# Retention between the halves of the gate jobs, context attention inside the projection

**Profiler page.** One profiled execution on the slowest core, in us unless ns is written; L12 is line 12 of the kernel. 1 busy time (PEld: TensorE's weight loads), 2 busy tenths in 40 slices (PEclk: granted clock), 3 DMA queues, 4 the chain that ended last, 5 costly groups with the idle time before them and its releaser, 6 DMA issues.

```text
span 1887.9 us, 32045 instructions
## 1 busy us (share of the span) xinstructions
PE 1738.1 (92%) x11810; PEld 1575.3 (83%) x11810; DVE 976.4 (52%) x1462; ACT 550.6 (29%) x984; POOL 162.4 (9%) x128
## 2 busy tenths in 40 slices
PE   4999886999999999999979988788999999999997
PEld 3878774459999999999978878543899999999996
DVE  4533245656764366346552423466576635653665
ACT  2411212523432133123342121243253313321331
POOL 0010001640000000000001000136000000000000
PEclk8999995999999999999989999779999999999997
DMA  8443500002323322322234361000213222222222
GB/s 305 164 135 135 179 1 1 1 23 68 112 71 130 111 67 76 126 67 61 73 100 139 130 210 36 1 1 1 68 46 89 67 89 67 67 90 67 67 67 67
DMA packets 168430, 159.21 MB, mean 84 GB/s; under 512 B 10244, under 2 KB 154108, under 8 KB 168188
## 3 DMA queue, kind: packets, MB, share of 16 engines
q1 hardware_dynamic: 166012, 149.32, 25.0%
q0 software_dynamic: 2304, 8.39, 1.3%
HBM read 154.54 MB, written 3.15 MB: 84 GB/s over the span
## 4 chain that ended last, share of the span: by engine, by line
issue 68%; PE 25%; DVE 4%; POOL 3%; ACT 1%; POOLq 0%; ACTq 0%; DVEq 0%
PE psum L528 24%; POOL rstd L2088 1%; POOL q_rs L2088 1%; DVE r_bc L1821 1%; DVE mx L1802 1%; DVE y_t L2045 0%; DVE act_hi L1825 0%; POOL p_sum L2080 0%; DVE rows L2049 0%; PE psum L982 0%; ACT qq L1352 0%; DVE o_raw L1824 0%; POOL act_lo L2062 0%; ACT pt L1365 0%; PE psum L951 0%
## 5 line engine op out<-in xcount | busy, mean ns | idle before, releaser
L528 PE MATMUL psum<-act_hi,w_hi 128*128 128x320 f32 x2048 | 494.3, 313 | 11.1 <-DVE act_lo L1535 8.7
L528 PE MATMUL psum<-act_lo,w_hi 128*128 128x320 f32 x2048 | 490.0, 310 | 0.0
L528 PE MATMUL psum<-act_hi,w_lo 128*128 128x320 f32 x2048 | 489.6, 310 | 0.0
L528 PEld LDWEIGHTS psum<-act_hi,w_hi 128*128 128x128 f32 x2048 | 349.2, 189 | 19.3 <-issue 17.2
L528 PEld LDWEIGHTS psum<-act_lo,w_hi 128*128 128x128 f32 x2048 | 350.1, 189 | 0.0
L528 PEld LDWEIGHTS psum<-act_hi,w_lo 128*128 128x128 f32 x2048 | 350.0, 189 | 0.0
L1514 DVE TENSOR_TENSOR w_lo<-w_stage,w_hi 128x1024 fp32r<-128x1024 f32 x192 | 227.7, 1222 | 48.5 <-ACT w_hi L1192 36.6
L1192 ACT ACTIVATE w_hi<-w_stage 128x1024 fp32r<-128x1024 f32 x188 | 189.0, 1047 | 185.4 <-PE psum L528 152.3
L528 PE MATMUL psum<-g_hi,w_hi 128*128 128x320 f32 x704 | 162.0, 311 | 6.6 <-DVE g_lo L2018 6.6
L528 PE MATMUL psum<-g_lo,w_hi 128*128 128x320 f32 x704 | 161.2, 310 | 0.0
L528 PE MATMUL psum<-g_hi,w_lo 128*128 128x320 f32 x704 | 161.0, 310 | 0.0
(11 more groups left out here) (240 smaller groups left out, 1961.6 us busy)
## 6 DMA issues: line engine op xcount, KB each, us to landing
w_stage<-in_w_up_dram SPq DMA_DIRECT2D x176, 256.0 KB, 3.5
m_stage<-in_w_mod_dram SPq DMA_DIRECT2D x64, 512.0 KB, 4.6
w_stage<-in_w_down_dram SPq DMA_DIRECT2D x80, 256.0 KB, 3.3
w_stage<-in_w_in_dram SPq DMA_DIRECT2D x72, 256.0 KB, 5.2
w_stage<-in_w_out_dram SPq DMA_DIRECT2D x32, 256.0 KB, 3.3
m_next<-in_w_mod_dram POOLq DMA_DIRECT2D x16, 512.0 KB, 5.3
m_pre_a<-in_w_mod_dram SPq DMA_DIRECT2D x10, 512.0 KB, 12.9
m_pre_b<-in_w_mod_dram SPq DMA_DIRECT2D x6, 512.0 KB, 15.6
```

The source lines that it names most:

```text
L528: return pe.matmul(out, lhs, rhs, start=start, stop=stop, skip_group_check=True)
```

**Old kernel.**

| | before |
|---|---|
| median of 3 runs | 1891.49 us (1891.32 to 1896.46) |
| the profiled execution | 1889.71 us |
| its span | 1887.9 us |
| PE busy | 1738.1 us, 92% |
| DVE, ACT, POOL busy | 52%, 29%, 9% |
| mean granted clock of PE | 0.952 |

**Computes.**

```
h = rms_norm(x) * (1 + sc1) + sh1
q, k, v, rq, rk, rv, gf, gb, fx = split(h @ w_in)
attn = gqa(q, k, v)              # context tokens see context keys, latent tokens cached and latent keys
o_f = retention(rq, rk, rv, gamma_f, s0_f)            # 4 heads of 64, chunks of 128 tokens:
#   a = (q k^T) * inner_decay;  o = a v + (q * q_decay) state
#   state = chunk_decay * state + (k * k_decay)^T v
o_b = the same over the reversed tokens, reversed back
ret = silu(gf) * head_group_norm(o_f) + silu(gb) * head_group_norm(o_b)
four = real(fft2(fx))
x = x + g1 * (concat([attn, ret, four]) @ w_out)
h2 = rms_norm(x) * (1 + sc2) + sh2
x = x + g2 * ((silu(gate) * val) @ w_down)            # gate, val: convolved halves of h2 @ w_up
```

**Change tried.**

- U_RV comes before U_FX. After job 9 PE makes the context scores, after 12 the turn, after 13 the values, each in C; ACT copies the values to `oc_sb`, in the place of `vT`. A for heads 0 and 1 is made after jobs 13 and 14.
- The retention goes in four steps s = 2t + r (pair of heads t, direction r), with one buffer `o_sb`, one `o_sq`, and PA only. The gate jobs are cut in halves of four k (`gate_half(f, h)`), in PB only, in the order gf 0, gb 0, gf 1, gb 1; steps of the retention stand between the halves.
- `within` and `across` run over the two heads of the pair inside the loop over chunks; `updates` makes 16 products of 64 columns in place of 8 of 128, and `states` 6 updates over 128 partitions in place of 12 over 64.
- `a_dec`, `k_dec`, `q_dec`, `probs_c` and `probs_t` lie in `x`. SP saves x to a DRAM tensor after unit 4 and its modulation tiles are issued (`x_saved`), and brings it back once the fourth step's sums are done (`x_back`), with unit 11's weights behind it. Their first users wait for `x_saved`, the residual waits for `x_back`.
- `qq` and `q_lo` of the first four heads are made between the steps, q_lo in shifted places (`(n + 4) % 6`). The first peaks stand beside the last step. Before its first exponential ACT waits for `ret_sum` and `oc_ok`.

Of the diff:

```diff
--- before.py
+++ after.py
-U_Q0, U_Q1, U_KV, U_RQ, U_RK, U_FX, U_RV, U_DFT, U_GF, U_GB = range(10)
+U_Q0, U_Q1, U_KV, U_RQ, U_RK, U_RV, U_FX, U_DFT, U_GF, U_GB = range(10)
...
+                    if u == 2:
+                        sp.dma_start(x_keep, x[:, :, :]).then_inc(x_saved, 16)
...
+                    if n == 0:
+
+                        sp.wait_ge(o_ps, 4 * L + 4)
+                        sp.wait_ge(x_saved, 16 * L + 16)
+                        sp.dma_start(x[:, :, :], x_keep).then_inc(x_back, 16)
...
+                        if j == 9:
+                            ctx_scores()
+                        if j in (10, 11):
+                            if j == 10:
+                                pe.wait_ge(tok_ok, 2 * L + 2)
+                            keys_turned(j - 10)
+                        if j == 12:
+                            ctx_turned()
+                        if j == 13:
+                            ctx_values()
+                            at_product(0, 0)
+                        if j == 14:
+                            at_product(0, 1)
...
+                def within(s):
...
+                    pe.wait_ge(adec_ok, 4 * L + 2 * t + 2)
                     for n in range(NT):
+                        for e in range(2):
+                            ins = mm(PA[HD * e:HD * e + HD, P * n:P * n + P],
                                      rv[:, n, P * t + HD * e:P * t + HD * e + HD], a_dec[e][:, r, P * n:P * n + P],
                                      n in (0, 4), False)
...
+                        if j == 10:
+
+                            act.wait_ge(nbc_ok, L + 1)
+                            act.wait_ge(x_saved, 16 * L + 16)
+                            for h in range(HEADS):
...
                 peaks_in(0)
+                leading(1)
                 peaks_in(1)
+                chain.clear()
+                act.wait_ge(ret_sum, 2 * L + 2)
+                act.wait_ge(oc_ok, L + 1)
                 for p in range(4):
```

More of the change, by code:

```diff
@@ L789, in _ @@
+                for u in range(U_GF):
                     for t in range(2):
@@ L914, in _ @@
+                pe.wait_ge(rv_ok, 2 * L + 2)
                 updates(0)
-                at_product(0, 1)
-                pair_free(L, 0, U_OUT)
-                pair_free(L, 1, U_OUT)
-                pe.wait_ge(rv_ok, 2 * L + 2)
-                within(0, 0)
+                gate_half(0, 0)
+                mixing(0)
+                within(0)
+                gate_half(0, 1)
+                mod_tiles(L, MT - 2)
+                pe.wait_ge(st_ok, 2 * L + 1)
+                mixing(1)
+                across(0)
@@ L920, in _ @@
+                mod_turned(L, 3)
+                gate_half(1, 0)
+                centre(0)
+                within(1)
+                across(1)
+                gate_half(1, 1)
+                variances(0)
                 at_product(1, 0)
-                within(0, 1)
-                across(0)
+                gate_half(2, 0)
+                centre(1)
                 at_product(1, 1)
                 updates(1)
-                pe.wait_ge(o_copied, 4 * L + 2)
-                within(1, 0)
@@ L958, in _ @@
-                ins.then_inc(oc_ps, 1)
+                gate_half(2, 1)
+                spread_powers(0)
+                pe.wait_ge(st_ok, 2 * L + 2)
+                within(2)
+                across(2)
+                variances(1)
+                gate_half(3, 0)
+                centre(2)
+                spread_powers(1)
+                within(3)
+                across(3)
+                variances(2)
+                gate_half(3, 1)
+                spread_powers(2)
+                centre(3)
@@ L1318, in osquares, with gate_out @@
-                def osquares(t):
-                    for r, w in enumerate("fb"):
-                        act.wait_ge(c_done, NC * L + C_USE[f"cen{t}{w}"] + 1)
-                        act.activation(o_sq[:, r, :], PC[:, 0:TOK], ACT.Square).then_inc(osq_ok, 1)
+                def gate_out(f):
+                    act.wait_ge(job_done, JOBS * L + 2 * U_GF + f + 3)
+                    act.activation(gates[f % 2][f // 2].rearrange("p (h n) -> p h n", h=2), halves(1),
+                                   ACT.Silu).then_inc(a_free if f % 2 == 0 else b_free, 1)
```

551 lines of the change are left out of this document (298 added, 253 removed).

**Forecast.** PE bounds the kernel, losing time to waits and half clock in the retention chain. Per layer 30.9 us, less 3, 3 and 0.5, left 24.4; 48.8 for two layers gave 1842.5 us, range 1823 to 1862.

**Effect.** The kernel now needs 3.3% less time.

The changed kernel took 1830.2 us (median of 4 runs, 1823.2 to 1842.3), the kernel before beside it 1894.0 us: ratio 0.967, 95% interval 0.961 to 0.973. A second measurement on another occasion gave 1830.4 (6 runs, 1818.7 to 1849.6) against 1892.2, ratio 0.966 (0.962 to 0.970). The slowest of these six (1849.6) lies over 1.5% above the fastest and counts as a slow run; the median of the other five is 1826.4. Forecast were 1842.5 in a range of 1823 to 1862. The execution that the profile shows took 1842.3 us, 1.8 more than its span of 1840.5, and is the slowest of its four; the forecast's sum had been made against a profiled execution and gave 1840.9 for it.

The account below looks back on a forecast made before the run.

Parts of the forecast that it names:

- Part 1: Projection: waits and inserted context work, less waits saved, add 7.75 us per layer; gate jobs begin at 216.9.
- (a): Behind projection job 9: PE's context scores wait 3.7 us for DVE's key copies and bias add.
- (b): Projection: context scores, turn, values and A for heads 0 and 1 insert 6.75 us of PE work.
- (c): Projection: values wait 0.7 us for a bias add, A 1.0 for ACT's copy out of psum C.
- (d): Projection: PE's 4.5 us of m_stage waits shrink to about 1; the 0.9 wait between key turns goes.
- Part 2: Gate jobs with retention between them: 63.4 us of PE work plus a 2.1 wait, 65.5, arrival 282.4.
- Part 3: Start of latent attention, bound by DVE: 16.6 us plus a 1.28 table load, first exponential at 300.3.
- The clock: Half-clock spells charged per layer: 3 us at the rv job behind job 9, 3 in the mixed section.
- The clock holds: Rival, chance 0.22: no half-clock spell in the mixed section or at job 9; 1829.5 us.
- Hand-overs are exposed: Rival, chance 0.26: three spells in the mixed section, two more 2 us waits per layer; 1851 to 1862 us.
- No gain: Rival, chance 0.03: no gate half covers its retention step; time about 1890 us.
- The half clock for the whole section: Rival, chance 0.03: the whole mixed section runs at half clock, +68 us for two layers, about 1960.

Follow-up runs that it names:

- e4: Changed kernel with modulation tiles moved from behind projection job 13 to jobs 14, 15 and mixing 2: 9 us below the unaltered changed kernel's 1830.4.
- e0: The changed kernel run again unaltered, beside the kernel before: 1830.4 us (6 runs), ratio 0.966.
- e3: Changed kernel with the chunk products ordered head by head, not alternating heads: total rose by 9 us, 2 of it in the clock-weighted span.
- e8: Changed kernel with the gates' Silu replaced by a plain copy: first peak to first exponential 17.4 us, against 18.8 and 18.7 in the changed kernel's first profile.
- e7: Changed kernel with nearly all of GpSimd's Fourier-row subtraction left out: first peak to first exponential 18.4 and 18.0 us, against 19.0 in the changed kernel run again.
- e6: Changed kernel with all gate halves ahead of the retention steps: 39 us slower than the changed kernel run again.
- e9: Changed kernel with context scores inside the job after job 9, modulation tiles off job 13 and centre(1) early: 1815.2 us, ratio 0.961 to the kernel before.

**Why the prediction came out as it did.**

**What bounds it: right.** The stretch of the earlier trace rows was where the time lay. Of its 76 us before, PE was idle for 21.6, and busy at half clock for 23.4, which cost 11.7: the waits were the larger part, the clock the smaller.

**Part 1, the projection: too early by 6 us** (`updates(0)` forecast at 216.9, with the 3 us charged for a spell at 219.9; found at 225.88). (a) the wait at the context scores, 3.7 forecast, was 3.59. (b) and the 3 us for a spell behind it came as put: the clock was 0.50 over 164 to 170 us. The two waits of (c) were 0.32 and 0.70, 1.0 for 1.7. (d) is the term that failed. PE's waits for m_stage were to shrink from 4.5 to about 1; they were 4.1, with 3.1 in one piece. I had argued that more work between short jobs gives the transfers more time; in fact the same waits were drawn together into one. The tile of that wait landed 7.2 us after its issue, with the DMA engines busy for 0.82 of 200 to 208 us; what held it up there wasn't tried apart. A second spell followed, 0.5 over 208 to 218 us, some 5 us, that no term had. These two are 8 us; the other terms were thus some 2 too high together, of which (c) is 0.7 and the rest has no place. e4 removes wait and spell: its `updates(0)` comes at 217.41, a pair of tiles (1.07) short.

**Part 2, the mixed section: mechanism right, high by 3 us.** Forecast were 65.5 and one spell of 3; found were 65.2 with one spell, 62.1 without (e0). So the work at full clock was put 3.1 us too high, of which these can be placed: updates take 1.15 and not 2.0 (twice, 1.7), `across` 1.09 and not 1.25 (four times, 0.6), and `within` comes every 1.25 (248.41 - 247.16) and not 1.35 (0.4). The wait before A of head 3, 2.1, was 1.79. The gain of alternating in `within` was 2.9 a layer (e3) where I had some 4.

**Packing.** `across` takes 1.09 for 16 instructions, 0.068 each, where before it was 2.56 / 32 = 0.080. The products now change row and column halves together, and that brought 15%. Products that alternate column halves alone take about the same, 0.066 (1.31 / 20). The Trainium skill's rule (TensorE: Matmul & The Clock Gate, Part 3) would have halved `across`; the trace doesn't agree.

**Part 3, the start of attention: 18.8 for 17.9.** DVE was the bound, the load of the table 1.28 and on the path (e8). What no term had was DVE's wait for GpSimd, 1.7 us, of which 0.4 to 1.1 reach the exponential (e7).

**The clock.** Charged were two spells of 3 us per layer. In layer 0 there were three in the stretches that the charge speaks of. In layer 1 the profile of after has half clock over 1050 to 1055, 1060 to 1065 and 1152 to 1160 us only; layer 0 gained 21.3 us up to the first exponential, and layer 1, from its job 8 to its own, 29.6, on both sides of the 24.4 forecast for each. The sum met an execution with much half-clock time, 0.959; the median run has 0.965 and is 12 us below. That is the size of this error, and it lies in what I took for a fixed cost and what is a spread. That the sum came within 2 us of the profiled execution is luck: part 1 was 6 us too early, part 2 3 us too late, and the two layers missed by 3 and 5 us in opposite directions. (The last step of the sum is 0.2 short as well: 1840.9 and 1.8 are 1842.7.)

**The rivals.** "The clock holds" (1829.5) has the median's number but not its mechanism: 63 us of half-clock loss are left, and PE still stood at half clock at job 9. "Hand-overs are exposed" failed in the mixed section: one wait there, 1.8 us. "No gain" failed by the result, and e6 shows what it had feared: with no gate half between them, six of the steps wait 0.9 to 2.6 us. The half clock for the whole section never came: 0.95.

**What to carry to other kernels.**

Where the critical engine stands in a chain of short dependent steps, put dense independent work between them: here 39 us came from the interleaving, some 25 of it as waits and the rest as clock. Then follow the waits that are left to a place with nothing beside it, and move that work inside a job that needs nothing of it, or later: the two edits of that kind gave 11 to 15 us together, though each alone is hardly clear of the spread. A wait that is only traded for another of its length is worth nothing, whatever one median says: look at the section, not at the total. And before half-clock time is called lost, ask whether another engine set the time there.

**What the runs showed of the hardware that I had not expected.**

- The same instructions with the same waits ran at half clock or not from one execution to the next (e0, beside the first profile). A dense stretch can fall too: around job 10 the kernel before and e9 have PE busy alike, for 2.40 of 5 us and then throughout, with other work in job 10. The windows, of before and then of e9 (PE's busy time, clock, DMA share, GB/s):

```profile
150.00:155.00 5.00, 2.40 (x22) 1.00 0.62 202
155.00:170.00 15.00, 15.00 (x134) 1.00 0.43 144
```

```profile
150.00:155.00 5.00, 2.40 (x18) 0.87 0.64 200
155.00:170.00 15.00, 15.00 (x115) 0.82 0.44 145
```

- So the spread of a kernel's runs is nearly all half-clock time: a loss of 53 to 83 us in the changed kernel. At the tile behind job 13 the length of the wait told much (ten of ten from 2.3 us on, three of eight below); elsewhere it didn't: the wait of 1.79 before A of head 3 had a spell in one profile and none in the next. What else decides is open.
- Half-clock time ahead of a wait for another engine is taken out of that wait: 3.6 us at the context scores without a spell before it, 2.1 to 2.7 behind one of 3.4 us, 1.3 behind one of 6.8.
- A DVE instruction of 0.16 us took 1.45 beside a GpSimd instruction.
- The order of products that write half of the partitions is worth a factor of 1.5 to 1.6: eighty take 8.0 us head by head and 5.1 with the heads alternating (e3).
